# Moving the low parts of the projection weights from POOL to DVE in a one-core attention and mixture-of-experts block

### Which function is being tuned?

```python
proj = jnp.einsum('bsd,dc->bsc', h, w_in[l])
q_a, k_a, v_a, q_b, k_b, v_b = jnp.split(proj, IN_SPLITS, axis=-1)
o_a = stick_breaking_attention(q_a, k_a, v_a)                       # heads of 64
o_b = sliding_window_sink_attention(q_b, k_b, v_b, rel_bias, sinks[l])
mixed = jnp.concatenate([_rmsnorm(o_a, ...), _rmsnorm(o_b, ...)], axis=-1)
h = _layernorm(DEEPNORM_ALPHA * h + jnp.einsum('bsc,cd->bsd', mixed, w_out[l]), ln1_g[l], ln1_b[l])
moe = hierarchical_moe(h, ...)                                       # 1 of 4 groups, 2 of its 8 experts
h = _layernorm(DEEPNORM_ALPHA * h + moe, ln2_g[l], ln2_b[l])
```

### What was edited?

In the rounds, the low parts of all chunks of the next round are subtracted by DVE: those of chunks 0 and 1 after the softmax denominators of this round, that of chunk 2 ahead of the last gain of the round, and that of chunk 3 behind it. POOL keeps only the squares for the RMS norms. In the output projection DVE makes the low parts of chunks 4 to 15, one semaphore (`out_lo`) counts them in order, and PE waits on that one. The loop over rounds on DVE is unrolled by two, as the place of a low part alternates between the halves of the ring. What is computed, the transfers and the lists of ACT and SP stay the same.

```diff
--- before.py
+++ after.py
@@ -269,7 +269,7 @@
         mix_mm, mix_a, mix_b, mix_stats = sem("mix_mm"), sem("mix_a"), sem("mix_b"), sem("mix_stats")
         ln_pow, parts_ready = sem("ln_pow"), sem("parts_ready")
         o_hi_ready, o_lo_ready = sem("o_hi_ready"), sem("o_lo_ready")
-        out_hi_ready, out_lo_pool, out_lo_dve = sem("out_hi_ready"), sem("out_lo_pool"), sem("out_lo_dve")
+        out_hi_ready, out_lo = sem("out_hi_ready"), sem("out_lo")
         ln_step, ln_stat, y_init = sem("ln_step"), sem("ln_stat"), sem("y_init")
 
         normed = [sem(f"normed{n}") for n in range(2)]
@@ -480,11 +480,6 @@
             for ahead in (sq_done, sq_b, sq_a):
                 pool.sem_inc(ahead, AHEAD)
 
-            def low_parts(n, u, c):
-
-                pool.wait_ge(hi_ready[c], n + 1)
-                pool.tensor_tensor(w_lo(4 * u + c), ring[:, 4 * u + c, :], w_hi(c), ALU.subtract).then_inc(lo_ready[c], 1)
-
             def square(s, which, raw_ready, done):
 
                 pool.wait_ge(raw_ready, s + 1 + AHEAD)
@@ -493,35 +488,12 @@
                 pool.wait_ge(done, s + 1 + AHEAD)
                 pool.tensor_tensor(sq_acc[:, which, :], sq_acc[:, which, :], squares[:, :], ALU.add).then_inc(sq_done, 1)
 
-            def pair(s, u, last):
-
-                low_parts(s + 1, 1 - u, 0)
-                low_parts(s + 1, 1 - u, 1)
+            with pool.Fori(0, PAIRS) as s:
                 square(s, 1, ob_raw, sq_b)
-                if last:
-                    square(s, 0, oa_raw, sq_a)
-                low_parts(s + 1, 1 - u, 2)
-                low_parts(s + 1, 1 - u, 3)
-                if not last:
-                    square(s, 0, oa_raw, sq_a)
-
-            for c in range(4):
-                low_parts(0, 0, c)
-            with pool.Fori(0, PAIRS // 2 - 1) as i:
-                for u in range(2):
-                    pair(2 * i + u, u, False)
-            for u in range(2):
-                pair(PAIRS - 2 + u, u, u == 1)
-
-            def out_low_parts(n):
-                pool.wait_ge(out_hi_ready, n - 3)
-                pool.tensor_tensor(w_lo(n % 8), ring[:, n % 8, :], w_hi(n), ALU.subtract).then_inc(out_lo_pool, 1)
-
+                square(s, 0, oa_raw, sq_a)
 
             pool.wait_ge(rms_step, 1)
             pool.tensor_tensor(rms, rms, cst[:, C_MH:C_MH + 4], ALU.pow).then_inc(rms_ready, 1)
-            for n in range(4, 16, 2):
-                out_low_parts(n)
 
             def ln_power(ln):
                 pool.wait_ge(ln_step, 3 * ln + 3)
@@ -780,12 +752,20 @@
             for ahead in (expo_raw, ot_ready):
                 dve.sem_inc(ahead, AHEAD)
 
+            def low_parts(n, u, c):
+
+                dve.wait_ge(hi_ready[c], n + 1)
+                dve.tensor_tensor(w_lo(4 * u + c), ring[:, 4 * u + c, :], w_hi(c), ALU.subtract).then_inc(lo_ready[c], 1)
+
+            for c in range(4):
+                low_parts(0, 0, c)
+
             def o_low_parts(g):
                 dve.wait_ge(o_hi_ready, g + 1)
                 dve.tensor_tensor(o_lo[:, 2 * g:2 * g + 2, :], oT[:, 2 * g:2 * g + 2, :], o_hi[:, 2 * g:2 * g + 2, :],
                                   ALU.subtract).then_inc(o_lo_ready, 1)
 
-            def pair(s, last):
+            def pair(s, u, last):
                 for e in range(2):
                     dve.wait_ge(logits_mm, 2 * s + e + 1)
                     dve.tensor_tensor(logits_b[:, e, 0:P], bank[3 + e][:, 0:P],
@@ -810,6 +790,8 @@
                                       ALU.mult).then_inc(probs_ready, 1)
                     dve.tensor_scalar(probs_b[:, e, P + HD:ZW], probs_b[:, e, P + HD:ZW], sums[:, e, 1:2], None,
                                       ALU.mult).then_inc(probs_ready, 1)
+                low_parts(s + 1, 1 - u, 0)
+                low_parts(s + 1, 1 - u, 1)
                 for e in range(2):
                     sp_e = softp[:, ZW * e:ZW * e + ZW]
                     dve.wait_ge(log_ready, 2 * s + e + 1)
@@ -843,19 +825,28 @@
                                           ALU.min).then_inc(expo_ready, 1)
                 if last:
                     o_low_parts(2)
+                else:
+                    low_parts(s + 1, 1 - u, 2)
                 gain(0, oa_raw)
-
-            with dve.Fori(0, PAIRS - 1) as s:
-                pair(s, False)
-            pair(PAIRS - 1, True)
-
-
-            for g in range(3, 8):
+                if not last:
+                    low_parts(s + 1, 1 - u, 3)
+
+            with dve.Fori(0, PAIRS // 2 - 1) as i:
+                for u in range(2):
+                    pair(2 * i + u, u, False)
+            for u in range(2):
+                pair(PAIRS - 2 + u, u, u == 1)
+
+
+            o_low_parts(3)
+            low_parts(PAIRS, 0, 2)
+            for g in range(4, 8):
                 o_low_parts(g)
+            low_parts(PAIRS, 0, 3)
 
             def out_low_parts(n):
                 dve.wait_ge(out_hi_ready, n - 3)
-                dve.tensor_tensor(w_lo(n % 8), ring[:, n % 8, :], w_hi(n), ALU.subtract).then_inc(out_lo_dve, 1)
+                dve.tensor_tensor(w_lo(n % 8), ring[:, n % 8, :], w_hi(n), ALU.subtract).then_inc(out_lo, 1)
 
 
             dve.wait_ge(ss_mm, 1)
@@ -875,14 +866,12 @@
             dve.reduce_sum(part_g, w_r.rearrange("p k c -> p c k"), AX.X).then_inc(parts_ready, 1)
             dve.reduce_sum(part_b, w_r_b.rearrange("p k c -> p c k"), AX.X).then_inc(parts_ready, 1)
             dve.wait_ge(rms_ready, 1)
-            out_low_parts(5)
+            out_low_parts(4)
             for dc in range(4):
                 dve.wait_ge(x_scaled, dc + 1)
                 b0 = 4 * (1 - dc % 2)
                 for which, done in ((0, mix_a), (1, mix_b)):
                     dve.wait_ge(mix_mm, 4 * dc + 2 * which + 2)
-                    if 4 * dc + 2 * which + 7 < 16:
-                        out_low_parts(4 * dc + 2 * which + 7)
                     if which:
                         dve.wait_ge(mix_a, 2 * dc + 2)
                     for a in range(TA):
@@ -890,6 +879,10 @@
                         dve.scalar_tensor_tensor(part, bank[b0 + 2 * which + a][:, :],
                                                  rms[:, 2 * which + a:2 * which + a + 1], part,
                                                  ALU.mult, ALU.add).then_inc(done, 1)
+                    if dc < 3:
+                        for n in (5, 6) if which == 0 else (7, 8):
+                            if 4 * dc + n < 16:
+                                out_low_parts(4 * dc + n)
                 dve.wait_ge(mix_b, 2 * dc + 2)
                 for a in range(TA):
                     dve.bn_stats(stats[:, a, dc, :], hx[:, a, 512 * dc:512 * dc + 512]).then_inc(mix_stats, 1)
@@ -1135,7 +1128,7 @@
                     if n < 4:
                         pe.wait_ge(lo_ready[n], PAIRS + 1)
                     else:
-                        pe.wait_ge((out_lo_pool, out_lo_dve)[n % 2], n // 2 - 1)
+                        pe.wait_ge(out_lo, n - 3)
                 hi = w_hi(n).rearrange("p (c d) -> p c d", c=4)
                 lo = w_lo(n % 8).rearrange("p (c d) -> p c d", c=4)
                 row = 4 * g + c
```

### Where does the old version spend its time?

The page is one execution under the profiler, slowest core; times in us unless marked ns, Lnnn a source line. Parts: engine busy times, 40 slices in busy tenths (PEclk is TensorE's granted clock), DMA queues, the critical chain, the costliest instruction groups (busy, mean ns, idle before and its releaser), DMA issues.

```text
span 1423.5 us, 15745 instructions
## 1 busy us (share of the span) xinstructions
PE 1033.5 (73%) x6508; PEld 614.8 (43%) x6508; DVE 403.0 (28%) x587; ACT 277.0 (19%) x426; POOL 253.0 (18%) x105
## 2 busy tenths in 40 slices
PE   7789888888997867865865865685596586668553
PEld 6678877777785513411421431241142143124211
DVE  5565666566645202000300300200030030011006
ACT  4254554545533100000100100000010010000002
POOL 3555554554733120000000000000000000000002
PEclk8899998999998888978978988898897888879876
DMA  9453444524956799999999999999999999999992
GB/s 287 101 139 88 115 118 119 146 93 152 365 186 282 282 421 421 421 421 421 422 422 422 422 422 422 422 422 422 422 422 422 422 422 423 422 422 422 422 422 107
DMA packets 133875, 467.07 MB, mean 328 GB/s; under 512 B 5072, under 2 KB 72656, under 8 KB 84176
## 3 DMA queue, kind: packets, MB, share of 16 engines
q1 hardware_dynamic: 132976, 466.51, 83.4%
q10 hardware_dynamic: 864, 0.06, 0.0%
HBM read 464.45 MB, written 2.10 MB: 328 GB/s over the span
## 4 chain that ended last, share of the span: by engine, by line
DMA 48%; PE 34%; DVE 11%; issue 4%; SPq 2%; ACT 1%; DVEq 0%; ACTq 0%; POOL 0%
DMA attention<-in_w_exp_down 16%; DMA ring<-in_w_exp_down 14%; DMA ring<-in_w_exp_up 13%; PE bank L1328 6%; PE bank L1373 6%; DMA attention<-in_w_exp_gate 4%; PE bank L1313 3%; PE bank L1117 3%; DVE attention L842 3%; PE bank L1118 2%; PE bank L1119 2%; DVE small L801 2%; PE bank L1146 2%; PE bank L1148 2%; PE bank L1147 2%
## 5 line engine op out<-in xcount | busy, mean ns | idle before, releaser
L1328 PE MATMUL bank<-ring,ot_arena 128*32 128x512 f32 x1536 | 236.5, 772 | 148.7 <-DMA ring<-in_w_exp_up 120.4
L1373 PE MATMUL bank<-ring,xt_arena 128*32 128x512 f32 x768 | 130.8, 843 | 110.5 <-DMA ring<-in_w_exp_down 110.5
L1328 PEld LDWEIGHTS bank<-ring,ot_arena 128*32 128x32 f32 x1536 | 61.6, 137 | 313.9 <-issue 313.8
L486 POOL TENSOR_TENSOR ring_r<-ring,ring_r 128x2048 fp32r<-128x2048 f32 x36 | 166.6, 4641 | 69.3 <-ACT ring_r L552 69.3
L528 POOL TENSOR_TENSOR small<-small,cst 128x2 f32<-128x2 f32 x2 | 1.4, 714 | 924.6 <-DVE small L902 924.6
L1117 PE MATMUL bank<-hx_r,ring_r 128*128 128x256 f32 x512 | 152.8, 298 | 7.9 <-issue 7.9
L1118 PE MATMUL bank<-ln_gb_r,ring_r 128*128 128x256 f32 x512 | 148.9, 291 | 0.0
L1119 PE MATMUL bank<-hx_r,ring_r 128*128 128x256 f32 x512 | 148.4, 290 | 0.0
L1373 PEld LDWEIGHTS bank<-ring,xt_arena 128*32 128x32 f32 x768 | 36.2, 146 | 204.9 <-issue 204.9
L1313 PEld LDWEIGHTS bank<-ot_arena,hx 128*128 128x128 f32 x512 | 114.1, 311 | 19.6 <-issue 18.7
L1313 PE MATMUL bank<-ot_arena,hx 128*128 128x128 f32 x512 | 116.6, 386 | 2.7 <-DVE hx L330 2.7
(11 more groups left out here) (195 smaller groups left out, 1315.3 us busy)
## 6 DMA issues: line engine op xcount, KB each, us to landing
ring<-in_w_exp_up SPq DMA_DIRECT2D x62, 2048.0 KB, 29.3
ring<-in_w_exp_down SPq DMA_DIRECT2D x48, 2048.0 KB, 29.5
ring<-in_w_exp_gate SPq DMA_DIRECT2D x34, 2048.0 KB, 30.5
ring<-in_w_in SPq DMA_DIRECT2D x32, 1024.0 KB, 9.0
attention<-in_w_exp_gate SPq DMA_DIRECT2D x15, 2048.0 KB, 26.1
ln_gb<-in_w_exp_gate SPq DMA_DIRECT2D x15, 2048.0 KB, 21.7
ring<-in_w_out SPq DMA_DIRECT2D x16, 1024.0 KB, 5.1
ln_gb<-in_w_exp_down SPq DMA_DIRECT2D x8, 2048.0 KB, 30.9
```

Source lines behind the costliest of these rows:

```text
L486: pool.tensor_tensor(w_lo(4 * u + c), ring[:, 4 * u + c, :], w_hi(c), ALU.subtract).then_inc(lo_ready[c], 1)
L1328: last = mm(to, xg[:, k, cols], w[u // 2][:, u % 2, DE * kk:DE * kk + DE], start=(k == 0), stop=(k == KD - 1))
L1373: last = mm(to, hid_t[:, j, cols], w[u // 2][:, u % 2, 512 * c:512 * c + 512], start=(j == 0), stop=(j == FT - 1))
```

### How fast was the old version?

| what | before |
|---|---|
| time, median of 3 runs (lowest to highest) | 1424.94 us (1424.17 to 1426.01) |
| time of the profiled execution | 1425.23 us |
| its span in the profile | 1423.5 us |
| PE busy | 1033.5 us (73%) |
| DVE busy | 403.0 us (28%) |
| ACT busy | 277.0 us (19%) |
| POOL busy | 253.0 us (18%) |
| DMA, HBM read | 464.45 MB, 328 GB/s over the span |
| mean granted TensorE clock | 0.858 of full speed |

### What happened to the run time?

Change in run time: -5.5%.

The kernel after takes 1345.32 us (median of 4 runs, 1345.16 to 1346.74) against 1425.33 us for the kernel before, run beside it: ratio 0.9445, 95% interval 0.9434 to 0.9456, so 80 us less. The forecast was 1376 us, in a range of 1366 to 1394 us: the direction was right, and the gain was 80 us where 49 us was forecast.

The account below looks back on a forecast made before the run. The prediction took PE to set the pace of the rounds and output projection, and DMA that of the experts. Gains of 43, 6 and 3 us against a 2.3 us loss made about -50 us: 1376 us, between 1366 and 1394.

Parts of the forecast that it names:

- The mechanism: Attention rounds: DVE is held while POOL's large subtraction lasts; a two-column operation takes 3.23 us instead of 0.23 us.
- The low parts (the subtractions that were POOL's) fit into DVE's gaps: Rounds: 9.2 us of added DVE work a round, 4.6 us in its wait for ACT's logarithms, the rest at round end.
- The strongest way to a slower kernel: Rounds: low parts miss DVE's gaps, 73 us come onto the path while 43 us go: 1455 us; slower had chance 0.04.
- PE's waits in the rounds vanish, -43 us: Rounds: PE's two waits on the softmax or stick-breaking chain, 34.2 + 9.1 = 43 us, vanish.
- The clock, -6 us: Rounds: with PE no longer pausing, its granted clock rises from 0.91 towards 1.00, some 6 us more gained.
- The setup, +2.3 us: Setup: the first low part now stands behind DVE's setup work, a loss of 2.3 us.
- The start of the output projection, -3 us: Output projection's start: DVE makes low parts of its input beside POOL; about 3 us gained, the stage itself staying PE-bound.
- The experts pass the gain on: Experts: bound by DMA, but their stream starts earlier and moves forward whole, so nothing is given back.

### Why the forecast fell short, step by step

The main cause of the measured gain: POOL's subtractions of 128 x 2048 elements, 4.62 us each, stopped DVE for as long as they ran, in operations that stand on the path to PE. Taken off POOL, they leave a kernel 80 us faster, and that is shown from both sides. When the kernel after was given useless subtractions of the same size on POOL in six of eight rounds, nobody reading them, it took 1406.70 us instead of 1345.32. With only the first four subtractions moved, the kernel took 1414.25 us instead of 1424.75, eight small DVE operations beside them shrinking from 21.4 to 4.9 us in all. And with only the subtractions of the rounds moved, it took 1357.18 us.

**The mechanism: right.** The forecast took it that a DVE operation on two columns, of 0.23 us by itself, lasts over 3 us because it is held until POOL's subtraction ends. In the kernel after, the same operation takes 228 to 230 ns in all of its 16 executions, and with POOL kept busy its median is 3405 ns.

**The low parts (the subtractions that were POOL's) fit into DVE's gaps: right.** 36 of them in setup and rounds, 2.29 us each, were added to DVE, and PE is idle for 0.14 us in 228 us of rounds. The strongest way to a slower kernel, low parts on the path, did not happen: DVE's wait for ACT's logarithms took in two of them a round and shrank from 50.3 to 14.2 us, and the others lay under a projection.

**PE's waits in the rounds vanish, -43 us: right.** PE's idle time went from 43.57 to 0.14 us.

**The clock, -6 us: the first mis-sized term; it gave -21.6 us.** The forecast saw that the granted clock would rise from 0.91 towards 1.00, but gave it 6 us, which came from no row. The profile before allowed an estimate: a mean of 0.91 over 293 us is short by 0.09 x 293 = 26 us of full-speed time, and PE was busy for 85% of the stretch, which gives about 22 us. PE's busy time in the rounds fell from 249.7 to 228.2 us for the same matmuls. That idling causes the drop is shown by filling PE's gap of 4.2 us, in seven of the eight rounds of the kernel before, with useless matmuls: the clock of the rounds rose to 0.99, the kernel's own matmuls took 16 us less, and it got 9.75 us faster, though DVE was held as before and PE did more. In the eighth round the gap stayed, and so did the drop to 0.50. What makes up the rest of the 21.6 us, besides that round's drop, was not run apart. The Trainium skill, "TensorE: Matmul & The Clock Gate", section "Part 1: The HAM clock gate (the "warmup" mystery)", has the array at 1.2 GHz by default and at 2.4 GHz once it has been busy; the 0.50 behind the gap of 4.2 us and the 1.00 of the rounds without gaps agree with it.

**The setup, +2.3 us: the second mis-sized term, and the wrong sign; it gave -10.8 us.** The forecast only counted that the first low part now stands behind DVE's eight subtractions for x_lo. It did not look at what those subtractions cost beside POOL: up to 5.03 us each, 21.4 us in all, and without POOL 0.68 us each, 4.9 us in all. PE waited for them: its first projection started 0.1 us after the last of them ended, while the low parts had been ready for 3 us. With the subtractions off POOL, PE's idle time before the first logits fell from 10.65 to 2.70 us, and its busy time by 2.9 us with a clock of 0.89 instead of 0.78. The same hold that the forecast saw in the rounds, and at the start of the output projection, was at work here too; it was applied to two of three places.

**The start of the output projection, -3 us: right;** the stage gave -3.6 us and is bound by PE at a clock of 1.00, as forecast. It took the same 85.4 us when the even ones of its low parts 4 to 15 stayed on POOL, so moving those gained nothing.

**The experts pass the gain on: right.** They begin 79.4 us earlier and take 953.4 us against 954.1.

The two wrong terms make up 15.6 + 13.1 = 28.7 us of the 30.7 us between 1376 and 1345.32 us. The forecast's terms (43 + 6 + 3 - 2.3) add up to about 50 us, which is 1375 us and not 1376; the rest is spread over the waits, the output projection and the experts, under 1 us each.

### What carries over to other kernels?

When a tiny DVE operation shows a mean duration many times its size (here 3.2 us for two columns), look at what POOL runs beside it, and add up the excess of *every* DVE group in *every* stage in which POOL has large elementwise work; an excess comes back as far as it lies on the stage's path: in the setup 16.5 us of it (21.4 to 4.9 us) were worth 10.5 us, as PE had other work in between. Moving such work from POOL to a DVE that has gaps can make DVE itself less busy (403 to 368 us here, with 42 instructions more). And when a change takes PE's idle time away, count the clock as well: (1 - granted clock) x stretch x PE's busy share, from the row of the stage, is an estimate of it as far as the clock comes back to 1.00. In the rounds it gives 22 us, and 21.6 us came on top of the 43.4 us that the waits were worth. Filling the gap alone gave less than the clock gave back (9.75 us of 16), as 6 us came back as waiting while DVE was still held.

### What did the runs show of the hardware that was not expected?

The hold works the other way round too. Timeline of POOL in the kernel after, two executions of the same addition:

```profile
66.80 0.73 POOL L489 TENSOR_TENSOR sq_arena<-sq_arena 128x256 f32<-128x256 f32 x1
...
75.44 2.86 POOL L489 TENSOR_TENSOR sq_arena<-sq_arena 128x256 f32<-128x256 f32 x1
```

and of DVE at that time:

```profile
75.43 2.28 DVE L758 TENSOR_TENSOR ring_r<-ring,ring_r 128x2048 fp32r<-128x2048 f32 x1
```

DVE's low part starts at 75.43 us, POOL's addition 0.01 us later, and the addition takes 2.86 us, what is left of DVE's instruction and then its own 0.7 us. It costs nothing here, as POOL is idle for 193 of the 228 us of the rounds. And not every DVE operation is stopped: in the kernel before, one with an operand in PSUM and a reduction of one SBUF operand took 0.34 and 0.29 us in the midst of a POOL subtraction that stopped the operation behind them for 3.1 us.
